# Expert stage in units of four 32-place strips as column groups, weights in 8 KB runs

**Profile.** One profiled execution on the slowest core, in us unless ns is written; L12 is line 12 of the kernel. 1 busy time (PEld: TensorE's weight loads), 2 busy tenths in 40 slices (PEclk: granted clock), 3 DMA queues, 4 the chain that ended last, 5 costly groups with the idle time before them and its releaser, 6 DMA issues. The chain is left out here.

```text
span 1691.3 us, 20315 instructions
## 1 busy us (share of the span) xinstructions
PE 1474.9 (87%) x7259; PEld 763.4 (45%) x7259; DVE 749.7 (44%) x1932; ACT 507.7 (30%) x956; POOL 170.6 (10%) x226
## 2 busy tenths in 40 slices
PE   4989879999999999989959998899707999999970
PEld 3456323554554444446636775355303444444430
DVE  5001814678688888657756664122241111111105
ACT  3102522353547772256633332000000111111110
POOL 0001000000000000000023330000042011110005
PEclk7999759999999999989979998899858999999995
DMA  7460402000021000300039996683106999999948
GB/s 207 104 256 30 154 25 75 1 1 2 24 100 60 26 20 18 125 13 2 2 76 399 425 425 283 240 298 127 53 1 189 340 347 353 355 352 352 356 151 316
DMA packets 150583, 282.60 MB, mean 167 GB/s; under 512 B 36920, under 2 KB 104152, under 8 KB 142136
## 3 DMA queue, kind: packets, MB, share of 16 engines
q1 hardware_dynamic: 125648, 162.00, 29.5%
q0 software_dynamic: 21264, 106.88, 17.0%
q10 hardware_dynamic: 3584, 12.58, 1.9%
HBM read 239.89 MB, written 46.65 MB: 169 GB/s over the span
## 5 line engine op out<-in xcount | busy, mean ns | idle before, releaser
L456 PE MATMUL x_psZ<-w,uT 128*128 128x512 f32 (+1 forms) x864 | 383.8, 599 | 6.3 <-PEq L65 6.3
L456 PEld LDWEIGHTS x_psZ<-w,uT 128*128 128x128 f32 (+1 forms) x864 | 156.8, 186 | 204.2 <-issue 203.2
L1937 PE MATMUL e_psG<-e_wgu,e_xT 128*96 128x512 f32 x512 | 226.7, 596 | 1.4 <-DVE e_xT L1992 1.4
L2003 DVE TENSOR_TENSOR e_h<-e_gate,e_psG 96x256 f32<-96x256 f32 x32 | 13.4, 418 | 310.5 <-ACT e_gate L1969 310.5
L1937 PEld LDWEIGHTS e_psG<-e_wgu,e_xT 128*96 128x96 f32 x512 | 81.4, 164 | 122.2 <-issue 122.2
L1572 PE MATMUL o_ps<-o_w,k_mixT 128*128 128x512 f32 (+1 forms) x288 | 129.3, 603 | 6.4 <-DMA o_w<-in_w_out 6.4
L1925 PE MATMUL e_psY<-e_wd,e_hT 128*96 128x512 f32 x256 | 116.9, 600 | 2.0 <-ACT e_hT L1975 2.0
L1076 DVE TENSOR_SCALAR_CACHE_REDUCE x_junk<-sc,x_mid 128x384 bf16<-128x384 f32 (+3 forms) x128 | 109.2, 910 | 1.1
L1572 PEld LDWEIGHTS o_ps<-o_w,k_mixT 128*128 128x128 f32 (+1 forms) x288 | 52.5, 187 | 71.2 <-issue 62.9
L1332 PE MATMUL s_psK<-k_identity,s_ring 128*128 128x128 f32 x512 | 65.3, 283 | 16.2 <-DMA s_ring<-in_cache_k,k_quarter_id 16.2
L1059 ACT ACTIVATE mask_s<-sc_s,x_nmid 64x2112 bf16<-64x2112 f32 x32 | 65.7, 2052 | 22.0 <-DVE x_nmid L1072 21.9
(11 more groups left out here) (324 smaller groups left out, 2011.8 us busy)
## 6 DMA issues: line engine op xcount, KB each, us to landing
e_wgu<-in_w_gate SPq DMA_DIRECT2D x32, 1024.0 KB, 11.9
e_wgu<-in_w_up SPq DMA_DIRECT2D x32, 1024.0 KB, 16.9
e_wd<-in_w_down SPq DMA_DIRECT2D x32, 1024.0 KB, 10.2
w<-in_w_in SPq DMA_DIRECT2D x6, 2048.0 KB, 9.3
y_rows<-e_y ACTq DMA_DIRECT2D x32, 384.0 KB, 7.3
y_rows<-sc SPq DMA_DIRECT2D x18, 512.0 KB
skew<-bias_rows SPq DMA_DIRECT2D x8, 576.0 KB
n_x<-in_x_prompt SPq DMA_DIRECT2D x8, 512.0 KB, 4.1
```

The costliest lines, as they stand in the source:

```text
L456: mm = nc.tensor.matmul(psZ[u % 2][:rows_of(i), :], A["uT"][:, k, cols_of(i)], w[:, c, k, :], start=(k == 0), stop=(k == KD - 1))
L1937: mm = nc.tensor.matmul(psG[:CAP, b, :], xT[:, b, k, :], wgu[:, j, k, :], start=(k == 0), stop=(k == KD - 1))
```

**Starting point.**

| what | before |
|---|---|
| time, median of 3 runs | 1689.25 us (1684.07 to 1692.43) |
| the profiled execution's span | 1691.3 us |
| TensorE matmuls busy | 1474.9 us (87%) |
| TensorE weight loads busy | 763.4 us (45%) |
| VectorE busy | 749.7 us (44%) |
| ScalarE busy | 507.7 us (30%) |
| DMA over the span | 282.60 MB, mean 167 GB/s |

**Computes.**

```python
D_MODEL, N_GROUPS, EXPERTS_PER_GROUP, TOP_EXPERTS, D_EXPERT = 1024, 4, 8, 2, 256

def _hmoe(u, w_group, w_expert, w_gate, w_up, w_down):
    ...
    # combine: one weight per token and expert, zero but for the 2 chosen experts
    h = (jax.nn.silu(jnp.einsum("nd,edf->nef", uf, w_gate))
         * jnp.einsum("nd,edf->nef", uf, w_up))
    h = h * combine.astype(h.dtype)[:, :, None]
    y = jnp.einsum("nef,efd->nd", h, w_down)
    return y.reshape(shape).astype(u.dtype)
```

**Modification.** Four slots of 96 places are worked off as three units of 128 places, each cut into four strips of 32. A strip belongs to one slot (strips 0 to 2 of unit 0 to slot 0, strip 3 to slot 1, and so on), and its matmuls use 32 columns of TensorE's array as a column group of their own, with the weights of its own slot. So a unit has 4 x 8 gate and up matmuls and 4 x 4 down matmuls. Slots 0 and 1 are both read by unit 0, slots 1 and 2 by unit 1, slots 2 and 3 by unit 2. A slot's weights are refilled behind the last unit that reads them; gate and up have one semaphore and down another. Gathers, gating, transposes and stores go by units of 128 rows.

The contraction index is dealt out anew: partition p holds rows 8p to 8p+7 of gate and up (one run of 8 KB in memory), and rows 2p and 2p+1 of down (8 KB). VectorE writes the normed rows and the gated product in the order that fits it, with a stride. Buffers of two become buffers of three (UNITS); the down accumulator becomes one buffer instead of two.

```diff
     for c, name in enumerate(("w_gate", "w_up")):
-        sp.dma_start(E["wgu"][:, j, :, c * DE:(c + 1) * DE], S[name][bass.ds(e, 1)].rearrange("o (k p) f -> p (o k) f", p=P)).then_inc(E["w_loaded"][j], 16)
+        sp.dma_start(E["wgu"][:, j, c, :], S[name][bass.ds(e, 1)].rearrange("o (p k) f -> p (o k f)", p=P)
+                     ).then_inc(E["gu_loaded"][j], 16)
 
 
 def load_down(sp, S, E, e, j):
 
-    sp.dma_start(E["wd"][:, j, :, :], S["w_down"][bass.ds(e, 1)].rearrange("o (k p) n -> p (o k) n", p=P)).then_inc(E["w_loaded"][j], 16)
+    sp.dma_start(E["wd"][:, j, :], S["w_down"][bass.ds(e, 1)].rearrange("o (p k) n -> p (o k n)", p=P)).then_inc(E["d_loaded"][j], 16)
...
-                        sp.dma_start(wr[:, :, :NG], S["w_group"].rearrange("(k p) n -> p k n", p=P)).then_inc(wr_loaded, 16)
-                        sp.dma_start(wr[:, :, NG:], S["w_expert"].rearrange("(k p) n -> p k n", p=P)).then_inc(wr_loaded, 16)
+                        sp.dma_start(wr[:, :, :NG], S["w_group"].rearrange("(p k) n -> p k n", p=P)).then_inc(wr_loaded, 16)
+                        sp.dma_start(wr[:, :, NG:], S["w_expert"].rearrange("(p k) n -> p k n", p=P)).then_inc(wr_loaded, 16)
...
-                nc.vector.tensor_scalar(xn[:n, i % 2, :], h[:n, i % 2, :], rstd[:n, i:i + 1], None, ALU.mult).then_inc(xn_ready, 1)
+                nc.vector.tensor_scalar(xn[:n, i % 2, :].rearrange("t (k p) -> t p k", k=KD), h[:n, i % 2, :].rearrange("t (p k) -> t p k", k=KD),
+                                        rstd[:n, i:i + 1], None, ALU.mult).then_inc(xn_ready, 1)
...
+    STRIP = 32
+    UNITS = RING * CAP // P
+    STRIPS = P // STRIP
+    slot_of = lambda v, s: (v * STRIPS + s) * STRIP // CAP
+    strip = lambda s: slice(s * STRIP, (s + 1) * STRIP)
+    first_unit = [min(v for v in range(UNITS) for s in range(STRIPS) if slot_of(v, s) == j) for j in range(RING)]
+    last_unit = [max(v for v in range(UNITS) for s in range(STRIPS) if slot_of(v, s) == j) for j in range(RING)]
...
+        xg = sb("xg", [P, UNITS, D])
+        ids = sb("ids", [P, UNITS], U32)
+        xT = sb("xT", [P, UNITS, KD, P])
+        gate = sb("gate", [P, UNITS, DE])
+        h = sb("h", [P, UNITS, DE])
+        hT = sb("hT", [P, UNITS, K2, P])
+        y = sb("y", [P, UNITS, D])
+        psX = ctx.enter_context(nc.psum_tensor("e_psX", [P, 2, 4, P], F32))
+        psG = ctx.enter_context(nc.psum_tensor("e_psG", [P, UNITS, 512], F32))
+        psY = ctx.enter_context(nc.psum_tensor("e_psY", [P, D], F32))
...
+            def body(it, v):
                 if isinstance(it, int) and it == 0:
                     return
-                e = it * RING + j
-                expert = sp.value_load(M["expert_of"][0:1, bass.ds(e, 1)], min_val=0, max_val=NE - 1)
-                sp.wait_ge(g_ready, e - (RING - 1))
-                load_gate_up(sp, S, E, expert, j)
-                sp.wait_ge(y_ready, e - (RING - 1))
-                load_down(sp, S, E, expert, j)
+                n = it * UNITS + v
+                for j in range(RING):
+                    if last_unit[j] == v:
+                        expert[j] = sp.value_load(M["expert_of"][0:1, bass.ds(it * RING + j, 1)], min_val=0, max_val=NE - 1)
+                        sp.wait_ge(g_ready, n - (UNITS - 1))
+                        load_gate_up(sp, S, E, expert[j], j)
+                for of in ((v - 1,) if v < UNITS - 1 else (v - 1, v)):
+                    for j in range(RING):
+                        if last_unit[j] == of:
+                            sp.wait_ge(y_ready, n - (UNITS - 1) + of - v)
+                            load_down(sp, S, E, expert[j], j)
...
+            def down(it, v):
+
+                n = it * UNITS + v
+                slot = v % UNITS
+                for j in range(RING):
+                    if first_unit[j] == slot:
+                        pe.wait_ge(E["d_loaded"][j], (it if v >= 0 else it - 1) * 16 + 16)
+                pe.wait_ge(hT_ready, n + 1)
+                if not at_start(it, v, 1):
+                    pe.wait_ge(y_taken, n)
                 for c in range(2):
                     for f in range(K2):
-                        mm = nc.tensor.matmul(psY[:, b, c * 512:(c + 1) * 512], hT[:, b, f, :], wd[:, j % RING, f, c * 512:(c + 1) * 512],
-                                              start=(f == 0), stop=(f == K2 - 1))
+                        for s in range(STRIPS):
+                            mm = nc.tensor.matmul(psY[strip(s), c * 512:(c + 1) * 512], hT[:, slot, f, strip(s)],
+                                                  wd[:, slot_of(slot, s), f, c * 512:(c + 1) * 512],
+                                                  start=(f == 0), stop=(f == K2 - 1), tile_position=(0, s * STRIP), skip_group_check=True)
                 mm.then_inc(y_ready, 1)
 
-            def body(it, j):
-                e = it * RING + j
-                b = j % 2
-                pe.wait_ge(w_loaded[j], it * 48 + 48)
-                pe.wait_ge(xT_ready, e * 2 + 2)
-                if not at_start(it, j, 2):
-                    pe.wait_ge(hT_ready, e - 1)
+            def body(it, v):
+                n = it * UNITS + v
+                for j in range(RING):
+                    if first_unit[j] == v:
+                        pe.wait_ge(E["gu_loaded"][j], it * 32 + 32)
+                pe.wait_ge(xT_ready, n * 2 + 2)
+                if not at_start(it, v, UNITS):
+                    pe.wait_ge(hT_ready, n - (UNITS - 1))
                 for k in range(KD):
-                    mm = nc.tensor.matmul(psG[:CAP, b, :], xT[:, b, k, :], wgu[:, j, k, :], start=(k == 0), stop=(k == KD - 1))
+                    for s in range(STRIPS):
+                        mm = nc.tensor.matmul(psG[strip(s), v, :].rearrange("p (c f) -> p c f", c=2), xT[:, v, k, strip(s)], wgu[:, slot_of(v, s), :, k, :],
+                                              start=(k == 0), stop=(k == KD - 1), tile_position=(0, s * STRIP), skip_group_check=True)
                 mm.then_inc(g_ready, 1)
-                turn(it, j + 1)
-                if not at_start(it, j, 1):
-                    down(it, j - 1)
-                pe.wait_ge(h_ready, e + 1)
+                turn(it, v + 1)
+                if not at_start(it, v, 1):
+                    down(it, v - 1)
+                pe.wait_ge(h_ready, n + 1)
                 for f in range(K2):
-                    mm = nc.tensor.transpose(psG[:, b, f * CAP:(f + 1) * CAP], h[:, b, f * P:(f + 1) * P], A["identity"][:CAP, :CAP])
+                    mm = nc.tensor.transpose(psG[:, v, f * P:(f + 1) * P], h[:, v, f * P:(f + 1) * P], A["identity"][:, :])
...
+                nc.vector.tensor_tensor(h[:, v, :].rearrange("t (f p) -> t p f", f=K2), gate[:, v, :].rearrange("t (p f) -> t p f", f=K2),
+                                        psG[:, v, DE:].rearrange("t (p f) -> t p f", f=K2), ALU.mult).then_inc(h_ready, 1)
...
-        M["token"] = sb(top, "m_token", [CAP, SLOTS], U32)
+        M["token"] = sb(top, "m_token", [P, SLOTS * CAP // P], U32)
...
-            E = {n: sb(et, "e_" + n, [P, RING, k, n_out]) for n, k, n_out in (("wgu", KD, 2 * DE), ("wd", DE // P, D))}
+            E = {"wgu": sb(et, "e_wgu", [P, RING, 2, KD * DE]), "wd": sb(et, "e_wd", [P, RING, DE // P * D])}
             late = stage_semaphores(nc, et, "late_")
-            E["w_loaded"] = [late(f"w_loaded{j}") for j in range(RING)]
+            E["gu_loaded"] = [late(f"gu_loaded{j}") for j in range(RING)]
+            E["d_loaded"] = [late(f"d_loaded{j}") for j in range(RING)]
```

More of the change, by code:

```diff
@@ L1694, in _ @@
             with nc.allow_non_contiguous_dma(reason="one token id per partition"):
-                sp.dma_start(M["token"][:, :], S["token_list"][:SLOTS * CAP, :].rearrange("(s c) o -> c (s o)", c=CAP)
+                sp.dma_start(M["token"][:, :], S["token_list"].rearrange("(s c) o -> c (s o)", c=P)
                              ).then_inc(read, 16)
@@ L1829, in experts @@
         sem = stage_semaphores(nc, ctx, "e_")
[L1830 to L1841, removed]
+        wgu = E["wgu"][:, :, :, :].rearrange("p j c (k f) -> p j c k f", k=KD)
+        wd = E["wd"][:, :, :].rearrange("p j (k n) -> p j k n", k=K2)
+        xg = sb("xg", [P, UNITS, D])
[8 more added lines that the diff above has]
+        psY = ctx.enter_context(nc.psum_tensor("e_psY", [P, D], F32))
+        x_loaded = [sem(f"x_loaded{v}") for v in range(UNITS)]
         gathers = sem("gathers")
@@ L1845, in experts @@
         y_ready, y_taken = sem("y_ready"), sem("y_taken")
-        y_stored = [sem(f"y_stored{j}") for j in range(2)]
+        y_stored = [sem(f"y_stored{v}") for v in range(UNITS)]
         block = ctx.enter_context(nc.Block())
         def rounds(engine, body):
-            for j in range(RING):
-                body(0, j)
+            for v in range(UNITS):
+                body(0, v)
             last = engine.value_load(M["last_round"][0:1, 0:1], min_val=NE // RING - 1, max_val=ROUNDS - 1)
```

(123 more changed lines are left out.)

**Estimate beforehand.** The prediction took transfers to bound the expert stage after the change: about 8 us, 259 us of refills and 18 us make 285 us, against 356 us before. Saving 71 us, it forecast 1618 us, range 1598 to 1650 us.

**After the run.** Change in run time: -3.5%.

| what | before | after |
|---|---|---|
| time, median of 4 runs each | 1687.99 us (1684.07 to 1692.43) | 1631.12 us (1623.91 to 1633.59) |
| ratio to before | 1 | 0.9654, 95% interval 0.9625 to 0.9683 |
| the profiled execution's span | 1691.3 us | 1622.0 us |
| expert stage in it, first gate and up matmul to the end of the last down | 363.4 us | 298.0 us |

The kernel is 3.5% faster, 57 us by the medians. The time is inside the predicted range, 13 us above the predicted time. The expert stage is 65.4 us shorter between the two profiled executions; their spans differ by 69.3 us. The profile after was taken of the fastest of its four runs. The stage's bounds before are these two lines of the timeline (start us, us, engine, line, op, count, idle before): 1636.15 + 5.37 - 1278.17 = 363.4.

A forecast was written before the change was run, and what follows sets the result against it.

The forecast's parts named there:

- TensorE sets the pace before: Expert stage before: TensorE never waits for weights; one expert's cycle is 11.13 us, 32 experts take 356 us.
- Four column groups share the time of one: Expert matmuls: those with 32 stationary columns take 0.11 us each against 0.44 us at full width, so four overlap.
- The strongest way to slower: Float32 matmuls' two passes let only two column groups overlap: unit 21 us, time about 1835 us; slower by over 0.5%: 0.05.
- A unit of about 11.4 us: Expert stage after: a unit of 128 places costs nearly an expert's 11.13 us cycle, with its wider transposes included.
- 274 us: TensorE's time for the expert stage after: 24 units of 11.4 us, 82 us less; TensorE alone gives 1607 us.
- Transfers at about 425 GB/s, a round in 37 us: Expert stage's DMA: longer runs lift the rate from 353 GB/s, so a round's 15.7 MB takes 37 us, not 44.5.
- So the stage becomes bound by the transfers, 285 us: Expert stage after: transfers set its length, about 8 us before the first refill, 259 us of refills, 18 us behind.
- the 259 us: Expert stage's weight transfers: seven refilled rounds of 37 us each at the full rate.
- The saving of 71 us: Expert stage: 356 us before less 285 us after.
- VectorE's strided writes off the path: VectorE's strided writes of the normed rows and gated product do not lie on the path that sets the time.

**Why the prediction was right in direction, half right in mechanism, and 13 us too low.**

The main cause of the gain: TensorE set the pace of the expert stage, and the column groups give it the same work in 24 units of 128 places instead of 32 experts of 96. The stage fell from 363.4 to 298.0 us in the profiled executions, the time from 1687.99 to 1631.12 us. The longer runs of the weights are the condition for about half of it: with the column groups and the old runs the kernel took 1658.55 us, with the longer runs alone 1688.93 us, as the kernel before (1688.97 us on that chip, where the changed kernel took 1627.44 us).

**TensorE sets the pace before: right.** It never waited for weights, one expert took 11.13 us, and the longer runs alone changed nothing (ratio 0.9987, interval 0.9971 to 1.0004).

**Four column groups share the time of one: right.** 64 matmuls with 32 stationary columns take 7.01 us, start to start, where 16 with 96 columns took 6.87 us. The strongest way to slower, that the two passes of each float32 matmul (two records each in the profile) let only two groups overlap, did not happen. The Trainium skill, page "TensorEngine Tiling (Array Packing)", section "Performance Considerations", gives a stationary side of 32 columns four-fold column tiling. These 7.01 us agree with it.

**A unit of about 11.4 us: wrong in size.** A unit takes 11.97 us. Wider transposes cost 0.57 us (0.36 for the tokens, 0.21 for the gated product), and the two sequences of column-group matmuls 0.27 us, about 0.14 us each whether they hold 16 steps or 8. The prediction allowed 0.27 us for all of this. Over 24 units 0.57 us too little is 13.7 us. TensorE's part of the stage is therefore not 274 us but 24 x 11.97 = 287 us, and 292.4 us with the stage's first and last waits: a run in which the down weights were never reloaded, and TensorE waited for no weights, showed just this stage.

**Transfers at about 425 GB/s, a round in 37 us: right.** From the fifth round on the rate is 422 GB/s and a round takes 37.2 us. With runs of 1 KB (gate and up) and 4 KB (down) it stops at 378 GB/s, a round takes 40.4 to 43.0 us, TensorE waits 24.0 us, and behind waits of 3.7 to 5.2 us its matmuls run for a while at a granted clock of 0.51 to 0.60 of full speed, near the lower of its two levels (1.2 GHz): 1658.55 us.

**So the stage becomes bound by the transfers, 285 us: half right, and the step that made the sum too low.** The prediction took TensorE's 274 us for the smaller bound and added up the stage from transfers alone: 8 us before the first refill, 259 us of refills at the full rate, 18 us behind the last. TensorE's bound was the larger one, 292.4 us. The first three rounds ran at TensorE's 35.2 to 36.5 us, while the loads made ahead lasted, and the fourth to eighth each began with a wait of 0.5 to 1.3 us. All waits for weights come to 5.6 us; 292.4 + 5.6 = 298.0 us, the stage as measured. Without the refills of down, a quarter less to move, the stage is these 5.6 us shorter (time 1621.08 us against 1627.44 us on the same chip), and a unit takes 11.97 us as before: the transfers delay the start of a round and slow nothing else.

In the prediction's own terms the one that was too small is the 259 us. By the trace's records of the 8 KB packets the first refill starts 10.1 us into the stage, the last one ends 269.5 us later, and 18.4 us follow. The sum let the transfers run at their full rate from the first refill, but a refill can start only when the last unit that reads its slot is done, and in the first 45 us of the stage they ran at 286 GB/s:

```profile
1276.00:1321.00 45.00, 44.11 (x378) 15.21 (x377) 6.89 (x12) 4.73 (x9) 5.33 (x9) 0.96 0.76 286
1321.00:1555.00 234.00, 228.41 (x2026) 76.15 (x2022) 32.80 (x57) 34.01 (x57) 19.69 (x35) 1.00 1.01 421
```

These two lines are stretches of the changed kernel: the time from the stage's start, then engines' busy us, the granted clock, the DMA share and GB/s at the end.

**The saving of 71 us.** The stage before was counted as 32 cycles, 356 us, without its start and end; it is 363.4 us. 363.4 - 298.0 = 65.4 us is what the stage saved. So 7.4 us too little before and 13.0 us too little after partly cancel, which is luck. The medians differ by 57 us in the first runs and by 61.5 us where both kernels ran again on one chip. From the first output-projection matmul to the first gate and up matmul the changed kernel takes 1.7 us longer: 214.3 us in the profile after, 212.6 us before. Of that, 0.5 us is a longer wait for the first gather and 0.6 us lies between the first transposes and the first gate and up matmul. What is left, 2 to 7 us, is within what the stage's start varies from run to run (10 us over six profiles), and its cause stays open.

**VectorE's strided writes off the path: right.** The normed rows take 1337 ns instead of 754 ns, the gated product 612 ns instead of 418 ns. With both strided, the long runs, and the experts one by one as before, the kernel took 1688.93 us against 1688.97 us.

**What to carry to other kernels.**

Where few rows meet each set of weights, four sets can share TensorE's array as column groups of 32. An estimate from these traces is 3.9 times the rate of one after the other (4 x 6.87 / 7.01), if one set of 32 columns alone takes the 6.87 us that 96 columns took, which was not run. Look for such matmuls elsewhere in the same trace to price it, and count the transposes at their new width.

Then ask at once whether the transfers can follow the new pace: their rate in a stage that TensorE paces is a demand and not a limit (348 GB/s with the old runs before, 378 GB/s when the column groups asked for more). Where two bounds are nearly equal, price both with their starts and ends: here the stage took the 292.4 us of TensorE and 5.6 us of waits, while a sum from the transfers at their full rate gave 285 us.

**What the runs showed of the hardware.**

The DMA share of busy time did not show how much was left: with runs of 8 KB it was 1.01 both at 348 GB/s (TensorE setting the pace) and at 417 GB/s, and with the old runs 1.06 both at 348 and at 375 GB/s. What showed the limit was a wait of TensorE for weights.

The length of the runs set the highest rate, 422 GB/s at 8 KB against 378 GB/s with 1 KB for gate and up and 4 KB for down. The traces' records of single DMA packets (medians, 1350 to 1540 us, both with the column groups) tell which length costs: a packet of 1 KB takes 49 ns, of 4 KB 162 ns, of 8 KB 311 ns, which is 20.9, 25.3 and 26.3 GB/s for each of the 16 DMA engines. So most of the loss lies with the 1 KB runs. The Trainium skill, page "DMA: Bandwidth & Descriptors", section "Why small descriptors are slow (HBM only)", tells of a fixed overhead of about 3 cycles per packet beside one cycle for each 32 bytes. An estimate from that page of the Trainium skill, 32/35 against 256/259, is about 8% less at 1 KB than at 8 KB; the packets' records give 21% less, so the measurement decides and that overhead is only part of it.

The same page of the Trainium skill, section "Where 436 GB/s comes from", gives about 358 GB/s as the memory's limit for a core, half of a stack's 716 GB/s for two cores, and says that it binds transfers between memory and SBUF, the core's on-chip buffer. Here 422 GB/s were moved with the program on one core, nine tenths of it reads from memory, so the measurement decides against that limit for this case.
